# Bias rows of the gates moved, one block combined earlier, S5 loads held back, and products of constants in the routing's waits

## What was changed

Five edits. The GM rows go from blocks 20 and 21 to blocks 1 and 2, and the GF rows from blocks 26 and 27 to the output projection. The squares of the last differential head, the root mean squares and the roots come one block later. At the last differential block VectorE combines before it takes the next block's maxima. GpSimd issues the S5 loads once the third chunk of modulation weights is used. And `warm(n)` puts n products of constants, 384 columns wide, whose result nothing reads, ahead of the waits of the routing and of the first expert block.

```diff
--- before.py
+++ after.py
@@ -305,10 +305,10 @@
             return PS[:, at0:at0 + TOK]
 
         val_steps = {4 * hd + 4 + i: (hd, (2 * i, 2 * i + 1)) for hd in range(DH) for i in range(3)}
-        sq_at = {4 * h + 7: h for h in range(DH)}
-        RMS_AT, DIAG_AT = 20, 21
-        root_at = {22 + h: h for h in range(DH)}
-        wide_at = {20: (M_G, 0), 21: (M_G, 1), 26: (F_G, 0), 27: (F_G, 1)}
+        sq_at = {4 * h + 7 + h // 3: h for h in range(DH)}
+        RMS_AT, DIAG_AT = 21, 22
+        root_at = {23 + h: h for h in range(DH)}
+        wide_at = {1: (M_G, 0), 2: (M_G, 1)}
 
 
         def turned_n(b):
@@ -316,8 +316,9 @@
 
 
 
-        b7_order = [what for h in range(DH) for what in (("o", h), ("ss", h))]
-        b7_order += [("wide", M_G, 0), ("wide", M_G, 1)] + [("root", h) for h in range(DH)]
+        b7_order = [("wide", M_G, 0), ("wide", M_G, 1)]
+        b7_order += [what for h in range(DH) for what in (("o", h), ("ss", h))]
+        b7_order += [("root", h) for h in range(DH)]
         b7_order += [("wide", F_G, 0), ("wide", F_G, 1)]
         b7_n = {what: n for n, what in enumerate(b7_order)}
 
@@ -499,6 +500,7 @@
 
             small(lst[:, :], a["s5_log_step"][0].rearrange("d (q g) -> (d q) g", g=2), "lst_in")
             small(lamr, a["diff_lambda"][0].rearrange("a b -> (a b)").partition_broadcast(P), "lam_in")
+            pool.wait_ge(sem("mod_used"), KD // 2 - 1)
             for r, name in enumerate(("s5_c_re", "s5_c_im")):
                 for twice in range(2):
                     small(cn[:, 4 * r:4 * r + 4, NS * twice:NS * (twice + 1)],
@@ -1002,6 +1004,8 @@
                 turn_first(b)
                 if b in val_steps:
                     values(*val_steps[b])
+                if b in wide_at:
+                    wide(*wide_at[b])
                 if b in sq_at:
                     squares(sq_at[b])
                 turn_rest(b)
@@ -1016,8 +1020,6 @@
                     squares(sq_at[b])
                 if b in root_at:
                     roots(root_at[b])
-                if b in wide_at:
-                    wide(*wide_at[b])
                 if b == 4 * (DH + 2):
                     pe.wait_ge(sem("pt_out"), turned_n(b - 1))
                     pair_values(DH + 1, slice(0, LAT)).then_inc(sem("o_l"), 1)
@@ -1030,12 +1032,13 @@
                 if b == len(blocks) - 1:
 
                     pe.wait_ge(sem("probs"), len(units) - 1)
-                    pe.wait_ge(sem("b7_free"), len(b7_order))
                     ring_wait(at[("out", 0)])
                     out_part(0, range(KD - 1))
                 turn_whole(b)
             ring_wait(at[("out", 1)])
+            wide(F_G, 0)
             out_part(1, range(KD - 1))
+            wide(F_G, 1)
             pe.wait_ge(sem("pt_out"), turned_n(len(blocks) - 1))
             pair_values(NHD - 1, slice(3 * P, 4 * P)).then_inc(sem("o_l"), 1)
             out_part(2, range(KD - 1))
@@ -1071,15 +1074,22 @@
                              start=(k == 0), stop=(k == KD - 1))
             ins.then_inc(sem("logits"), 1)
 
+            def warm(n):
+                for _ in range(n):
+                    mm(bank(3, 3 * P), ones, CST[:, 0:3 * P], start=True, stop=True)
+
+            warm(8)
             pe.wait_ge(sem("mask"), 1)
             for t in range(NLT):
                 ins = mm(PS[0:NE, 2560:2561], mask[:, t, :], ones[:, 0:1], start=(t == 0), stop=(t == NLT - 1))
             ins.then_inc(sem("cnt"), 1)
             mm(bank(6, P), tri, mask.rearrange("p t e -> p (t e)"), start=True, stop=False)
+            warm(1)
             pe.wait_ge(sem("cum"), 1)
             mm(bank(6, 96, 32), ones, cum.rearrange("p t e -> p (t e)"), start=False, stop=False)
 
             mm(bank(4, P), ones, tri, start=True, stop=True)
+            warm(1)
             pe.wait_ge(sem("nb"), 1)
             ends = PS[0:NE, 2568:2571]
             mm(PS[:, 2564:2567], ones[0:NE, :], fqh[0:NE, :], start=True, stop=True)
@@ -1095,16 +1105,19 @@
             mm(bank(6, NE, 192), qb_b[0:NE, :], opp128[0:NE, :], start=True, stop=False)
             mm(bank(6, NE, 192), hb_b[0:NE, :], tri128[0:NE, :], start=False, stop=True)
             mm(bank(6, NE, 224), hb_b[0:NE, :], ident[0:NE, 0:NE], start=True, stop=True).then_inc(sem("place"), 1)
+            warm(3)
             pe.wait_ge(sem("cmp"), 1)
             mm(PS[0:1, 3584:3584 + NBLK], ones[0:NE, 0:1], cmph[0:NE, :], start=True, stop=False)
             mm(PS[0:1, 3584:3584 + NBLK], wexp[0:NE, :], cmpq[0:NE, :], start=False, stop=False)
             mm(PS[0:1, 3584:3584 + NBLK], wexp[0:NE, :], cmpf[0:NE, :], start=False, stop=True).then_inc(sem("bt"), 1)
+            warm(5)
             for k in range(TOPK):
                 pe.wait_ge(sem("spread"), k + 1)
                 for t in range(NLT):
                     ins = mm(bank(5, 2 * NBLK), lane1[:, k, t, :], blk1[:, t, 0:2, :].rearrange("p c b -> p (c b)"),
                              start=(k == 0 and t == 0), stop=(k == TOPK - 1 and t == NLT - 1))
                 ins.then_inc(sem("filled"), 1)
+                warm(3)
 
             pe.wait_ge(sem("routed"), 1)
 
@@ -1181,7 +1194,9 @@
                 down(b - 1, size_before, j, i)
                 turn_hid(b, size)
 
+            warm(5)
             turn_rows(0)
+            warm(2)
             up(0, "half", 0, 1)
             turn_rows(1)
             turn_hid(0, "half")
@@ -1959,20 +1974,25 @@
                 dve.wait_ge(sem("b7_free"), b7_n[("ss", h)] + 1)
                 cp(sml[:, 508:509], epsb[:, :]).then_inc(sem("ssq"), 1)
 
+            def add_wide(term, half):
+                dve.wait_ge(sem("b7"), b7_n[("wide", term, half)] + 1)
+                dve.wait_ge(sem("gm_in" if term == M_G else "gf_in"), 16)
+                g = (GM if term == M_G else GF)[:, 512 * half:512 * half + 512]
+                tt(g, g, bank(7), ALU.add).then_inc(sem("b7_free"), 1)
+
+            NBD = DH * NLT
             maxima(0)
             maxima(1)
             for b in range(len(blocks)):
-                if b + 1 < len(blocks):
+                if b + 1 < len(blocks) and b + 1 != NBD:
                     maxima(first_u(b + 1))
                 combine(b)
+                if b + 1 == NBD:
+                    maxima(first_u(b + 1))
                 if b + 1 < len(blocks) and last_u(b + 1) > first_u(b + 1):
                     maxima(last_u(b + 1))
                 if b in wide_at:
-                    term, half = wide_at[b]
-                    dve.wait_ge(sem("b7"), b7_n[("wide", term, half)] + 1)
-                    dve.wait_ge(sem("gm_in" if term == M_G else "gf_in"), 16)
-                    g = (GM if term == M_G else GF)[:, 512 * half:512 * half + 512]
-                    tt(g, g, bank(7), ALU.add).then_inc(sem("b7_free"), 1)
+                    add_wide(*wide_at[b])
                 if b in sq_at:
                     sums_of_squares(sq_at[b])
                 if b == DIAG_AT:
@@ -1989,6 +2009,8 @@
                         diagonal(h + 1)
 
 
+            add_wide(F_G, 0)
+            add_wide(F_G, 1)
             dve.wait_ge(sem("xr_in"), 16 * NLT)
             dve.wait_ge(sem("b7_free"), len(b7_order))
             def add_mixer(t):
```

## The program it belongs to

```python
terms = adaln_terms(c, w_mod, b_mod)        # six modulation rows; silu(c) @ w_mod + b_mod
z = modulate(rms_norm(x), sh_m, sc_m) @ w_in
s5 = s5_mixer(z[0], ...)                    # needs s5_b_*, s5_c_*
diff = rms_norm((softmax(q1 k1) - lam * softmax(q2 k2)) @ v, subln_g)   # 4 heads
mla = softmax(q k) @ v                      # 4 latent heads
x = x + g_m * (concat(s5, diff, mla) @ w_out)     # g_m is one of the six rows
h = modulate(rms_norm(x), sh_f, sc_f)
f = hier_moe(h)                             # top-1 of 4 groups, top-2 of 8 experts; silu(h w1) * (h w3) @ w2
out = rms_norm(x + g_f * f)                 # g_f too
```

## Where the time went without the edit

| what | before |
|---|---|
| median of three runs | 1022.34 us |
| profiled execution, its own time | 1025.14 us |
| its span in the profile | 1023.2 us |
| mean granted TensorE clock | 0.923 of full |
| busy: PE / DVE / ACT / POOL | 86% / 42% / 24% / 14% |
| DMA share, 515 to 530 us | 0.72 |
| DMA share, 530 to 545 us | 0.69 |
| DMA share, 560 to 600 us | 0.99 |

### Profiler output for the unedited kernel

The page is one execution under the profiler, slowest core; times in us unless marked ns, Lnnn a source line. Parts: engine busy times, 40 slices in busy tenths (PEclk is TensorE's granted clock), DMA queues, the critical chain, the costliest instruction groups (busy, mean ns, idle before and its releaser), DMA issues.

```text
span 1023.2 us, 12697 instructions
## 1 busy us (share of the span) xinstructions
PE 875.7 (86%) x4407; PEld 438.5 (43%) x4407; DVE 426.3 (42%) x1091; ACT 247.0 (24%) x560; POOL 146.0 (14%) x385
## 2 busy tenths in 40 slices
PE   3699999999989899999649999999999977767860
PEld 1355556554445454544523444444444532332320
DVE  2485867924378735423741223221222321121126
ACT  3431022201257634321211111111111221111112
POOL 4202200220000000000001212221221221221210
PEclk8599999999999977999759999999999998898995
DMA  9933502446630230001978999999999999999946
GB/s 292 398 106 106 123 1 88 74 143 228 251 128 1 89 118 1 1 20 42 372 312 345 380 421 418 421 419 419 421 421 420 419 417 419 417 419 418 419 198 250
DMA packets 53125, 264.88 MB, mean 259 GB/s; under 512 B 11347, under 2 KB 13707, under 8 KB 26208
## 3 DMA queue, kind: packets, MB, share of 16 engines
q1 hardware_dynamic: 40320, 246.04, 59.6%
q0 software_dynamic: 12592, 18.29, 6.9%
q10 hardware_dynamic: 176, 0.05, 0.0%
HBM read 266.71 MB, written 22.26 MB: 282 GB/s over the span
## 4 chain that ended last, share of the span: by engine, by line
PE 44%; issue 37%; POOL 5%; DVE 5%; DMA 5%; ACT 1%; POOLq 1%; SPq 0%; DVEq 0%; ACTq 0%
PE PS L731 14%; PE PS L992 5%; PE PS L918 5%; DMA BIG<-in_w_mod 3%; PE PS L925 3%; POOL held L580 2%; PE PS L641 2%; PE PS L696 2%; PE PS L955 2%; POOL BIG L589 2%; DMA BIG<-xh_d,gidx 1%; PE PS L964 1%; PE PS L1145 1%; PE PS L803 1%; PE PS L1070 1%
## 5 line engine op out<-in xcount | busy, mean ns | idle before, releaser
L731 PE MATMUL PS<-BIG 128*128 128x512 f32 (+2 forms) x352 | 139.8, 553 | 0.0
L731 PEld LDWEIGHTS PS<-BIG 128*128 128x128 f32 x352 | 64.2, 190 | 68.6 <-issue 68.3
L1167 PE MATMUL PS<-BIG,GM 128*64 128x512 f32 x336 | 80.7, 624 | 7.1 <-DMA BIG<-in_moe_w 6.0
L1148 PE MATMUL PS<-S5Z,QKV 128*128 128x512 f32 x192 | 83.4, 592 | 0.0
L1145 PE MATMUL PS<-BIG,QKV 128*64 128x512 f32 x288 | 68.7, 630 | 8.6 <-DMA BIG<-in_moe_w 5.5
L580 POOL TENSOR_TENSOR held<-held 1x1 f32<-1x1 f32 x147 | 26.9, 183 | 311.0 <-PE PS L1121 165.7
L2280 DVE TENSOR_TENSOR QKV<-PS,QKV 64x512 f32<-64x512 f32 x50 | 34.4, 688 | 85.0 <-PE PS L1167 56.7
L1464 ACT ACTIVATE QKV<-PS,fcp 128x128 f32<-128x128 f32 x128 | 48.2, 457 | 58.6 <-PE PS L1121 57.9
L1138 PE MATMUL PS<-BIG,QKV 128*32 128x256 f32 x768 | 48.1, 400 | 13.4 <-DMA BIG<-in_moe_w 13.4
L992 PE MATMUL PS<-BIG 128*128 128x512 f32 x128 | 56.0, 594 | 0.0
L1148 PEld LDWEIGHTS PS<-S5Z,QKV 128*128 128x128 f32 x192 | 36.1, 190 | 43.0 <-issue 43.0
(11 more groups left out here) (477 smaller groups left out, 1175.4 us busy)
## 6 DMA issues: line engine op xcount, KB each, us to landing
BIG<-in_moe_w SPq DMA_DIRECT2D x84, 1024.0 KB, 21.3
BIG<-in_moe_w SPq DMA_DIRECT2D x21, 2048.0 KB, 25.6
S5Z<-in_moe_w SPq DMA_DIRECT2D x40, 1024.0 KB
BIG<-in_w_mod SPq DMA_DIRECT2D x12, 2048.0 KB, 7.5
S5Z<-in_moe_w SPq DMA_DIRECT2D x10, 2048.0 KB
BIG<-in_w_in SPq DMA_DIRECT2D x3, 2048.0 KB, 10.6
QKV<-in_x SPq DMA_DIRECT2D x8, 512.0 KB, 14.8
BIG<-in_w_out SPq DMA_DIRECT2D x2, 2048.0 KB, 12.3
```

Source lines behind the costliest of these rows:

```text
L731: ins = mm(dst[:, c0:width], hT[:, k, tok], wslot(n, width)[:, k, c0:width], start=(k == 0), stop=(k == KD - 1))
L1148: ins = mm(bank(2 + m), hgT[:, k, :], w13(side)[:, m, k, :], start=(k == 0), stop=(k == KD - 1))
L1167: ins = mm(PS[64 * n:64 * n + 64, 2560:3072], hidT[:, k % 2, 64 * (k // 2):64 * (k // 2) + 64], w2s(side)[:, k, 512 * n:512 * (n + 1)], st ...
```

## Forecast, written ahead of the run

Bounds in turn: modulation weights' DMA, TensorE with short waits in the attention, then the expert weight stream. Terms 4 + 4 + 6 + 5 = 19 us, less 3 possibly swallowed, gave 1006 us, between 997 and 1016.

## Timing with the edit

The edit saved 1.0% of the run time.

The changed kernel takes 1010.99 us (median of six runs, 1007.64 to 1014.33) against 1020.86 us (six runs, 1020.14 to 1022.74): ratio 0.9899, 95% interval 0.9877 to 0.992, so 9.9 us or 1.0% faster. The profiled execution of after took 1011.23 us, close to its median; that of before took 1025.14 us, 4.3 us above its median. The two traces therefore differ by 13.9 us (spans 1023.2 and 1009.3), more than the times do.

What follows compares the result with a forecast made beforehand.

Steps and rivals of the forecast that it cites:

- Nothing is lost behind the first expert block: From the first expert block on: time won earlier comes off the end, less 3 us for weight stream and later S5 columns.
- Start: Modulation weights' DMA at the start: three stretches from 10 to 25 us lack about 2.5 MB, 6 us; 4 kept.
- The waits and the wide rows: Attention: waits of 0.96 and about 2 us go, four wide rows at 1.05 us return partly; together 4 us saved.
- The clock of the attention: Half clock for about 16 us from 378.6 us and 6 us near 360 us; without it 11 us saved, 6 counted.
- Routing and first block: First expert block 9.87 to 6.9 us; with routing products at full clock 6 us go, 5 after late warm products and prefetch.

## Review

### Why the prediction was right in direction and too large in size

The forecast was 1006 us, 16 us less than before, with a range of 997 to 1016; measured were 1010.99 us against 1020.86, 9.9 us less.

**The main cause.** No single edit makes the gain; three parts do, and each alone makes the kernel faster. The modulation weights arrive sooner because the S5 loads no longer run among them: the wait for the last chunk ends at 35.3 us instead of 39.9, and the later loads alone made the kernel 5.6 us faster (ratio 0.9945). The attention spends less time at half clock: between the first values and the first latent pair 7.1 us instead of 23.9. With two wide rows gone from it as well, this way takes 81.0 us instead of 90.2, and the attention's edits alone gave 5.3 us (0.9948). It does not wait less: TensorE stands idle for 5.6 us of that way, 4.1 before. The first expert block runs at the full clock, 7.09 us instead of 9.87, and the products of constants alone gave 3.6 us (0.9965). They sum to 14.5 us where all together gave 9.9; each is known to about 3 us either way, so the runs do not contradict a plain sum. The kernel before also took 1020.86 us beside the changed kernel, but 1023.57 us (25 runs, 1019.61 to 1032.13) beside the kernels with one part, and there the changed kernel with only the wide rows put back was 14.2 us faster by the medians.

**Nothing is lost behind the first expert block: right.** From the end of that block on, eight traced kernels need 479.8 to 481.4 us, though the block began anywhere from 520.8 to 532.8 us, and so every microsecond ahead of it counts. The 3 us that the forecast took off for what the weight stream and the later S5 columns might swallow were not swallowed.

**Start, forecast 4 us: right.** The queues moved 424 GB/s instead of 266 between 20 and 25 us, and TensorE's wait for the last chunk ended 4.6 us sooner. The 6 us from which the 4 were kept are a slip, though: 332, 288 and 266 GB/s in the three stretches of 5 us lack 1.9 MB against 419 GB/s, not 2.5, and that is 4.4 us. The traces' 5.0 us up to the first scores hold some 1.7 us of chance: the last chunk ran at half the clock in that execution of before (3.68 us) and at the full clock (1.97) in four other kernels with the same loads. At equal clock the lead is 3.3 to 4.6 us.

**The waits and the wide rows, forecast as 4 us saved in the attention: wrong, and the step that failed.** By the estimate given with the clock below they lost 2.3 us instead. The prediction had about 3 us of waits go, ahead of the last combination and of the squares, and let the rows return only partly in the first blocks and at the output projection.

The waits moved on. TensorE's wait at the last combination fell from 2.43 to 1.11 us and that for the squares (0.91 us, not the 2 of the forecast) went, but now it waited 1.04 and 2.76 us for exponentials in the blocks behind, up to 373.27 and 383.33 us. The longer of the two had been covered: ScalarE loads one table for the root mean square and another to return to the exponential, 1.28 us each, and in before it did so from 385.53 us on, while TensorE worked at half the clock and did not wait. The Trainium skill ("ScalarE: Activation LUTs", section "What ACT_TABLE_LOAD costs") gives about 1283 ns for the load itself; this trace agrees with 1.28 us.

The rows return in full and more. Blocks 1 and 2 took 4.73 us each with a row instead of 3.73, although TensorE has idle time in each of them: VectorE waits 0.93 us for the row's product, adds it in 0.69 us and only then takes the next maxima, for which ScalarE waits 0.90 us. Behind these blocks TensorE ran 3 us at half clock, as it did in the kernel with the attention's edits alone and in none of the six kernels without rows there. Together blocks 0 to 4 went from 21.4 to 24.85 us. At the output projection TensorE never waits, and two rows of 1.05 us with their surroundings made it 2.3 us longer. With the rows put back in the latent blocks these 5.8 us went away and 4.2 came back there, a loss of 1.6 us for the move, by the stretches of one execution each.

**The clock of the attention, forecast 6 of 11 us: about right in the traces.** From the first scores to the first latent pair the changed kernel has 10.2 us at half clock (7.1 of them behind the first values) where before had 23.9. Half of the difference, 6.9 us, is an estimate of what the clock gave, from the granted clock of each microsecond. All of the attention with the output projection gained 4.6 us in the traces, where the forecast had 10; so the waits and the rows lost 2.3. How much of the clock's part is owed to the edits is not shown: an unchanged attention had 23.9 us at half clock in two traces and 13.7 in a third.

**Routing and first block, forecast 5 us: near in the changed kernel, and partly luck.** The block gave 2.8 us, about as forecast. The routing gave 1.7 us: five products of constants began at half the clock and took 5.19 us, and VectorE waited 1.41 us for the products behind them (1.01 in before). With the products of constants alone the clock fell elsewhere, VectorE waited 2.36 us for products that stood behind two of them, and the routing became 1.4 us longer; the block and the routing together (45.2 us) were then no shorter than in some kernels without these products (44.8 to 46.5).

**The base of the sum.** The durations came from one execution of before that was 4.3 us slower than its median, with a half-clock stretch of 16 us that is not there in each execution. The traces differ by 13.9 us, near the 16 that were forecast: 5.0 at the start, 6.9 by the clock, 4.5 in the routing and the first block, less 2.3 for the waits and the rows. The medians differ by 9.9.

### What to carry to other kernels

A lead ahead of a stage that runs at its DMA limit reached the end whole here; so look for short transfers that run among the large ones that TensorE waits for. Moving a small step off a busy engine pays only where the step lands outside a circle of waits and outside a stretch in which that engine never rests: price it there, not where it leaves. Products that only keep the clock up must end before the work behind them is ready, also at half the clock, and a term that rests on the clock of one profiled execution should be checked against that execution's own time beside the median. A wait that is removed is worth its length only if no other wait lies covered behind it: look for the next one on the engine that ends it.

### What the runs showed of the hardware that was not expected

TensorE's granted clock fell in the routing although it was nearly always at work: 7.65 us busy of 8.00 from 500 to 508 us in the changed kernel, at a mean of 0.57. The clock had been full from 491 us on; ahead of the fall stood a wait of 1.28 us and then, from 494.75 to 499.6 us and without a gap, mostly products with 1 to 128 columns. The five products of constants, 384 columns wide, that began at 503.88 us took 1.6 times as long as at the full clock (10 records in 5.19 us against 6 in 1.95), and the clock came back only during them, after 507 us. With the wide rows put back the clock fell at the same place, for some 3 us. The same code also met different clocks in kernels that differ only behind it: 16 products of the last modulation chunk took 3.68 or 1.97 us from one execution to another.
